# Expert weights in longer contiguous runs, and a round's TensorE order with the sums in two groups of three

### Which function is being tuned?

```python
def run(args):                       # one block of an expert's rows
    xe, e = args
    return (jax.nn.silu(xe @ w_g[e]) * (xe @ w_u[e])) @ w_d[e]
# w_g, w_u: (32, 1024, 512); w_d: (32, 512, 1024)
y_assign = yb[dest].astype(jnp.float32) * flat_w[order][:, None]
return jax.ops.segment_sum(y_assign, tok_sorted, num_segments=N)
```

### Which lines change?

The rows of the contraction are dealt out to the partitions in another order: of gate and up, partition p held rows k·512 + 4p + c (k the half, c from 0 to 3), and holds rows 8p + 4k + c; of down, rows k·256 + 2p + c become 4p + 2k + c. So the two halves of one partition stand side by side in memory (16 KB); the places in SBUF are dealt out so that they do there too. For gate and up of experts 8 to 21, and for down of experts 3 to 30, one transfer of 2 MB replaces the two of 1 MB; gate and up then wait for the second half's products of three rounds earlier, and the products wait for both halves. Elsewhere the halves stay separate transfers. The rows handed to the experts and the hidden values are permuted to match. In a round, the transposes of rows move ahead of the first sum, the last sum ahead of the transposes of hidden values, and VectorE's order follows.

```diff
-        WGU = [a[f"w_exp_{x}"].rearrange("e (k p c) n -> e p k (c n)", k=2, c=4) for x in ("gate", "up")]
-        WD = a["w_exp_down"].rearrange("e (k p c) n -> e p k (c n)", k=2, c=2)
+        WGU = [a[f"w_exp_{x}"].rearrange("e (p k c) n -> e p k (c n)", k=2, c=4) for x in ("gate", "up")]
+        WD = a["w_exp_down"].rearrange("e (p k c) n -> e p k (c n)", k=2, c=2)
...
-        PLACE = [(0, 1, 2, 3, 4, 5), (2, 4, 0, 1, 3, 5), (0, 2, 4, 5, 1, 3)]
+        PLACE = [(0, 1, 2, 3, 4, 5), (2, 3, 0, 1, 4, 5), (0, 1, 4, 5, 2, 3)]
...
+        WHOLE_GU, WHOLE_D = range(8, 22), range(3, NE - 1)
+        WHOLE = [x.rearrange("e p k n -> e p (k n)") for x in (WGU[0], WD, WGU[1])]
+        def load_whole(sp, k, e):
+            slot, at_ = e % 3, PLACE[e % 3][2 * k]
+            sp.dma_start(W[slot][:, at_:at_ + 2, :].rearrange("p k n -> p (k n)"), WHOLE[k][e]).then_inc(S[f"wl{slot}{'ada'[k]}"], 16)
+        def whole(J, kind="a"):
+            return isinstance(J, int) and J in (WHOLE_D if kind == "d" else WHOLE_GU)
+        def of_half(r0, k):
+            return ps[r0:r0 + SLOTS, 0, :].rearrange("s (p k c) -> s k p c", k=2, c=2)[:, k]
...
             def load_gu(J):
+                if whole(J):
+                    sp.wait_ge(S["gu_done"], 2 * (J - 3) + 2)
+                    load_whole(sp, 0, J)
+                    load_whole(sp, 2, J)
+                    return
                 sp.wait_ge(S["gu_done"], 2 * (J - 3) + 1)
...
             def load_d(J):
                 sp.wait_ge(S["d_done"], J - 2)
+                if whole(J, "d"):
+                    load_whole(sp, 1, J)
+                    return
...
-                    last = A(sg[k * SLOTS:(k + 1) * SLOTS, b, :], ps[0:SLOTS, 0, k * 256:(k + 1) * 256], ACT.Silu)
+                    last = A(sg[k * SLOTS:(k + 1) * SLOTS, b, :].rearrange("s (p c) -> s p c", c=2), of_half(0, k), ACT.Silu)
...
-                if part % 2 == 0:
-                    pe.wait_ge(S[f"wl{slot}{'ab'[half]}"], landings(J))
+                if part == 0:
+                    pe.wait_ge(S[f"wl{slot}a"], landings(J, "a"))
+                elif part == 2 and not whole(J):
+                    pe.wait_ge(S[f"wl{slot}b"], landings(J, "b"))
...
-                if J >= 2:
-                    combine(J - 2, 0)
                 if J + 1 < NE:
                     rows_T(J + 1)
                 if J == 2:
                     pe.wait_ge(S["jei_ok"], 1)
                 if J >= 2:
+                    combine(J - 2, 0)
                     combine(J - 2, 1)
                     combine(J - 2, 2)
...
                     combine(J - 2, 4)
+                    combine(J - 2, 5)
                 hidden_T(J)
-                if J >= 2:
-                    combine(J - 2, 5)
...
-                h_columns(J)
                 if J:
                     low_rows(J - 1)
                 if J >= 2:
                     add(J - 2, 5)
+                h_columns(J)
```

More of the change, by code:

```diff
@@ L419, in load_at, with landings @@
             load_piece(sp, slot, PLACE[slot].index(place), e)
+        WHOLE_GU, WHOLE_D = range(8, 22), range(3, NE - 1)
[7 more added lines that the diff above has]
+            return ps[r0:r0 + SLOTS, 0, :].rearrange("s (p k c) -> s k p c", k=2, c=2)[:, k]
         def slot_of(J):
             return J % 3 if isinstance(J, int) else OVSLOT
-        def landings(J):
-            return 32 * (J // 3 + 1) if isinstance(J, int) else J * 32 + 32 * (NOV0 + 1 - NE)
+        def landings(J, kind):
+            each_ = {"a": 32, "b": 0, "d": 16}[kind]
+            if not isinstance(J, int):
+                return J * 32 + sum(each_ if whole(i, kind) else 32 for i in range(OVSLOT, NE, 3)) + 32 - 32 * NE
+            held = 16 if kind == "d" and J % 3 == 2 else 0
+            return sum(each_ if whole(i, kind) else 32 for i in range(J % 3, J + 1, 3)) - held
         def two(J):
@@ L638, in _ @@
             sp.dma_start(gmix[:], a["norm_ffn"].rearrange("(p c) -> p c", c=DC)).then_inc(S["wout_in"], 16)
-            sp.dma_start(gex[:], a["norm_ffn"].rearrange("(k p c) -> p k c", k=2, c=4)).then_inc(S["wout_in"], 16)
+            sp.dma_start(gex[:], a["norm_ffn"].rearrange("(p k c) -> p k c", k=2, c=4)).then_inc(S["wout_in"], 16)
             sp.wait_ge(S["b_tr"], step_of(2, 2, 2) + 1)
@@ L1072, in normed_rows @@
                     act.wait_ge(S["hn_out"], 16 * turn(t))
-                A(x[0:r, :], h[0:r, t, :], C, scale=rn[0:r, t:t + 1]).then_inc(S["hn_wr"], 1)
+                A(x[0:r, :].rearrange("r (k p c) -> r k p c", k=2, c=4), h[0:r, t, :].rearrange("r (p k c) -> r k p c", k=2, c=4),
+                  C, scale=rn[0:r, t:t + 1]).then_inc(S["hn_wr"], 1)
                 act.wait_ge(S["hn_wr"], turn(t) + 1)
@@ L1896, in down @@
                         pe.wait_ge(S["f_pl"], 6)
-                    pe.wait_ge(S[f"wl{slot}d"], landings(J) - 16 if slot == 2 else landings(J))
+                    pe.wait_ge(S[f"wl{slot}d"], landings(J, "d"))
                     if isinstance(J, int) and J == 2:
@@ L2784, in times_up @@
                 for k in range(2):
-                    x = sg[k * SLOTS:(k + 1) * SLOTS, b, :]
-                    last = STT(x, x, w[k * SLOTS:(k + 1) * SLOTS, :], ps[SLOTS:2 * SLOTS, 0, k * 256:(k + 1) * 256], ALU.mult, ALU.mult)
+                    x = sg[k * SLOTS:(k + 1) * SLOTS, b, :].rearrange("s (p c) -> s p c", c=2)
+                    last = STT(x, x, w[k * SLOTS:(k + 1) * SLOTS, :], of_half(SLOTS, k), ALU.mult, ALU.mult)
                 last.then_inc(S["hm_ok"], 1)
```

### What did one profiled run look like?

One profiled execution on the slowest core, in us unless ns is written; L12 is line 12 of the kernel. 1 busy time (PEld: TensorE's weight loads), 2 busy tenths in 40 slices (PEclk: granted clock), 3 DMA queues, 4 the chain that ended last, 5 costly groups with the idle time before them and its releaser, 6 DMA issues.

```text
span 935.0 us, 11388 instructions
## 1 busy us (share of the span) xinstructions
PE 915.1 (98%) x4401; PEld 464.6 (50%) x4401; DVE 595.2 (64%) x1178; ACT 197.0 (21%) x433; POOL 62.0 (7%) x70
## 2 busy tenths in 40 slices
PE   9999999999999999999999999999999999999997
PEld 6565778877554445634343343343343333333543
DVE  3106441547876684654776776776786766768885
ACT  3111211003756212411111111111111110111411
POOL 3100041000000000010000000000000000000000
PEclk9999999999999999999999999999999999999999
DMA  8690364240002796779999999999999999999502
GB/s 299 220 316 1 80 191 145 64 156 2 1 1 66 199 361 220 306 268 409 421 418 419 420 418 420 418 420 419 420 418 420 419 419 418 419 421 401 217 22 74
DMA packets 75307, 260.58 MB, mean 279 GB/s; under 512 B 12602, under 2 KB 36550, under 8 KB 50388
## 3 DMA queue, kind: packets, MB, share of 16 engines
q1 hardware_dynamic: 70000, 248.51, 68.4%
q0 software_dynamic: 4080, 8.93, 2.8%
q10 hardware_dynamic: 1172, 2.40, 0.7%
HBM read 252.72 MB, written 13.08 MB: 284 GB/s over the span
## 4 chain that ended last, share of the span: by engine, by line
PE 83%; SPq 10%; DMA 3%; DVE 2%; issue 1%; ACT 0%; POOLq 0%; DVEq 0%
PE ps L1198 75%; SPq L415 10%; DMA w<-in_w_exp_down 3%; PE ps L1579 2%; PE ps L1848 1%; PE ps L1222 1%; PE ps L1883 1%; PE ps L1233 0%; DMA xg<-hn_rows,sidx 0%; PE ps L1582 0%; PE ps L1319 0%; PE ps L1388 0%; DVE probs L2427 0%; PE ps L1404 0%; PE ps L1244 0%
## 5 line engine op out<-in xcount | busy, mean ns | idle before, releaser
L1198 PE MATMUL ps<-w,xe 128*64 128x512 f32 x1024 | 228.6, 596 | 7.7 <-DMA w<-in_w_exp_up 6.8
L2822 DVE TENSOR_TENSOR h<-h,ps 128x1024 f32<-128x1024 f32 x120 | 143.2, 1214 | 107.5 <-PE ps L1198 107.4
L1198 PEld LDWEIGHTS ps<-w,xe 128*64 128x64 f32 x1024 | 69.9, 137 | 147.3 <-issue 132.4
L1198 PE MATMUL ps<-w,hT 128*64 128x512 f32 x504 | 115.4, 599 | 0.6 <-DMA w<-in_w_exp_down 0.6
L1198 PE MATMUL ps<-yk,ST 128*128 128x512 f32 (+1 forms) x320 | 105.3, 431 | 0.7 <-DVE yk L2812 0.5
L1198 PE MATMUL ps<-xT,wring 128*128 128x272 f32 x384 | 100.4, 401 | 0.0
L1198 PEld LDWEIGHTS ps<-xT,wring 128*128 128x128 f32 x384 | 68.6, 190 | 24.9 <-issue 12.2
L1198 PE MATMUL ps<-wring,xT 128*32 128x128 f32 (+2 forms) x368 | 77.7, 404 | 0.4 <-DVE xT L2096 0.4
L1135 ACT ACTIVATE sg<-ps 64x256 f32<-64x256 f32 x64 | 24.1, 377 | 252.2 <-PE ps L1198 241.0
L1198 PEld LDWEIGHTS ps<-yk,ST 128*128 128x128 f32 (+1 forms) x320 | 48.6, 174 | 56.8 <-issue 26.7
L818 POOL DMA_INDIRECT xg<-hn_rows,sidx x32 | 32.4, 1014 | 636.4 <-PE ps L1848 367.4
(11 more groups left out here) (391 smaller groups left out, 970.9 us busy)
## 6 DMA issues: line engine op xcount, KB each, us to landing
w<-in_w_exp_gate SPq DMA_DIRECT2D x64, 1024.0 KB, 22.2
w<-in_w_exp_up SPq DMA_DIRECT2D x64, 1024.0 KB, 24.5
w<-in_w_exp_down SPq DMA_DIRECT2D x63, 1024.0 KB, 25.5
wring<-in_w_in SPq DMA_DIRECT2D x12, 512.0 KB, 6.4
wpg<-in_w_ple_gate SPq DMA_DIRECT2D x2, 2048.0 KB, 18.3
biaslines<-blrow SPq DMA_DIRECT2D x1, 2560.0 KB, 10.2
h<-in_x_prompt SPq DMA_DIRECT2D x4, 512.0 KB, 8.0
wring<-in_w_in SPq DMA_DIRECT2D x2, 1024.0 KB, 7.2
```

What stands on the lines that cost most here:

```text
L1198: return nc.tensor.matmul(out, l, r, start=start, stop=stop, skip_group_check=skip)
L2822: TTn(h[0:r, t, :], h[0:r, t, :], both(b, r), ALU.add).then_inc(S["hadd"], 1)
```

### What were the times without the change?

| what | before |
|---|---|
| time, median of 3 runs | 938.47 us (937.03 to 938.55) |
| the profiled execution: its time, its span | 936.85 us, 935.0 us |
| TensorE busy, share of the span | 915.1 us, 98% |
| VectorE, ScalarE, GpSimd busy | 64%, 21%, 7% |
| read from HBM, written | 252.72 MB, 13.08 MB |
| chain that ended last | PE 83%, SP queue 10%, DMA 3%, DVE 2% |

### Did it help?

Change in run time: -0.29%.

The changed kernel takes 935.25 us (median of 11 runs, 933.67 to 938.2) against 938.47 us before, run beside it: a ratio of 0.9971, 95% interval 0.9961 to 0.9981. The profiled execution, the fastest of the 11, has a span of 931.8 us, 3.2 us less than that of before.

A forecast was written before the change was run, and what follows sets the result against it. The prediction took the DMA weight stream to set the end, with TensorE able to follow. Longer runs would save at most 7 us, likelier 5, giving 933.5 us, range 928 to 938.2; TensorE's own saving was not added.

The forecast's parts named there:

- The DMA stream sets the end: Experts' rounds: weights need 15.0 us a round, TensorE 14.0; TensorE waits 6.8 us, last down weights land near 857 us.
- 16 ns per packet, so at most 7 us, likelier 5: Weight stream: one 16 KB packet saves about 2.5% over two of 8 KB, on some 280 us of stream.
- Two groups of sums instead of four save 0.4 us a round, some 12 us in all: TensorE's rounds: each group costs about 0.23 us on top; over 29 rounds; alone this would only lengthen the waits.
- the reserve: TensorE's room to follow a shorter stream: 6.8 us of waits and 12 us from the new order in hand.
- Asking later for gate and up costs nothing: Weight queue: later requests for gate and up cost nothing while the queue is some 20 us deep.
- Halves that alternate in memory might slow the split transfers: Split or 2 MB transfers running 1% slower add some 4 us, to 942 us; chance of any slower result 0.11.

### Why the prediction came out as it did

The time, 935.25 us against 938.47 before, lay in the forecast range of 928 to 938.2 us, 1.75 us above the likeliest value of 933.5. The direction and its main reason held; one step, that the new order saves TensorE time, was wrong, and the size of the stream's gain was set too high.

**The main cause of the gain: weights in runs of 16 KB instead of 8 KB per partition.** With them the 16 DMA engines moved 425 GB/s from 490 to 640 us instead of 419, and the last down weights landed at 853.6 us instead of 856.8; behind that both kernels take the same 78.0 us. With the halves loaded apart again, all else as changed, the kernel took 939.13 us at 419 GB/s. With transfers of 2 MB that keep runs of 8 KB it took 937.82 us, also at 419 GB/s. So it is the length of a run, and neither the size of a transfer nor the place of the rows nor the order does it alone. With the long runs and the old order the kernel took 936.14 us at 426 GB/s, 0.9981 of the kernel before beside it, against 0.9971 for the whole change; the intervals overlap, so that the order adds a little beside long runs is not excluded. Runs of 4 KB in the kernel before took it to 955.29 us at 408 GB/s.

**"The DMA stream sets the end": right.** Before, a round took TensorE 14.0 us and the stream 15.0 us, and TensorE, once its lead was used up, waited 7.4 us for weights. With the long runs, the old order and 26 MB of down weights left out, no such wait was left and the kernel took 929.61 us, some 9 us less than before, not the 62 us that 26 MB are worth at 419 GB/s. After the change 3.7 us of waits remain: the stream still sets the end, by less.

**"16 ns per packet, so at most 7 us, likelier 5": the mechanism held, the term was too large.** The forecast drew a line through the times of packets of 8 KB (316 ns) and of about 1 KB (52 ns); the second point counts only packets that carry no expert weights, while all packets outside of 450 to 720 us average 109 ns for 2.5 KB, and the line through that point gives about the same, 17 ns. The packets' own times in the two traces still give some 13 ns: 98.3% of 16 x 150 us for 61.19 MB before is 315.9 ns per 8 KB, and 97.6% for 62.08 MB after is 618.2 ns per 16 KB. But these times overlap, as the shares of all queues add up to 101.3% before and 100.5% after, so they are not the stream's: the bytes moved in the same 150 us give 312.7 and 616.8 ns, 8.6 ns saved per pair, and runs of 4 KB against 8 KB gave 8.9 ns. Whether this cost belongs to the packet or to the length of a run in memory no run here separates. Fifty-six transfers of 2 MB save 128 packets each, 448 on each of 16 engines; at 8.6 ns that is 3.9 us. From the first products of round 1 to the last landing the changed kernel took 436.7 us, the one before 440.4: 3.7 us less. Of these 0.5 us were lost ahead, since round 1 began that much later in the profiled execution (416.98 instead of 416.44 us), which leaves the 3.2 us of the spans. That the medians differ by 3.2 us too is partly luck, as single executions spread by 4 us.

**"Two groups of sums instead of four save 0.4 us a round, some 12 us in all": wrong.** A round took 14.01 us before and 14.02 us after. The forecast read the start-up cost from a single sum (0.47 us) and a group of four (1.20 us), and took the transposes between the groups for free of it. In the traces without waits for weights, the sums did get shorter, by 0.28 us a round, and the transposes longer by 0.29 us, where they now stand beside full-precision products instead of between sums; that this neighbour is the reason was not tried apart. With the stream out of the way the new order took 930.76 us and the old one 929.61 us, where the forecast's step would have made 12 us. The step did not hurt the forecast's time, as it was only counted as a reserve; the reserve was TensorE's waits alone, 7.4 us, and the change used half of it.

**"Asking later for gate and up costs nothing": right.** The kernel with transfers of 2 MB in runs of 8 KB asks as late, and its stretch from round 1 to the last landing is 440.4 us, as before.

**"Halves that alternate in memory might slow the split transfers": hardly.** With all halves apart in the new places the stretch was 440.8 us, 0.4 us more, and the rate 419 GB/s.

### What carries over to other kernels?

When a load stream runs without gaps, as this one did, the length of its runs still counts at 8 KB: lay the data out so that one partition's piece is one run, before making transfers larger. Take the cost of a packet from bytes moved in a full stretch at two run lengths, as packets' own times overlap and here said 13 ns instead of 8.6. A saving read from one kind of instruction is to be checked on its neighbours in the new order: count the whole round from start to start, since what one kind saves another may lose, as here.

### What did the runs show of the hardware that was not expected?

Each packet costs the stream 8.6 to 8.9 ns beside its bytes from 4 KB to 16 KB, while transfers of 2 MB instead of 1 MB at equal runs of 8 KB changed nothing: 440.4 us from the first products of round 1 to the last landing in both.

Transposes of 128 x 128 in float32 take more time next to full-precision products than between fp32r sums: four 0.50 instead of 0.39 us, two 0.32 instead of 0.14 us, from their start to that of the next instruction. Why was not tried.

With the new places of the rows TensorE waited 1.0 to 1.2 us for the first gathered rows, in all five traces that have them, against at most 0.3 us in the three that have the old places. In the changed kernel:

```profile
PE ps L1876 <- DMA xg<-hn_rows,sidx: 1.0, 1, 1.0
```

In the chain the gather takes 4.89 us in the changed kernel and 4.06 us before. This small loss goes with the places of the rows and not with the long runs, as it is there with all halves apart (1.1 us) and not with transfers of 2 MB in the old places (0.3 us). The one load of weights issued beside the gather, 512 KB of down weights in runs of 4 KB that now lie 16 KB apart instead of 8 KB, is slower too: it took 4.7 to 4.9 us to land in the same five traces and 3.9 to 4.0 us in the other three. That this load holds up the gather was not tried; the cause stays open.
